# Three token tiles of the first attention head's projection, computed in the mLSTM's tail and in the lambda stage

**Trace summary.** The page is one execution under the profiler, slowest core; times in us unless marked ns, Lnnn a source line. Parts: engine busy times, 40 slices in busy tenths (PEclk is TensorE's granted clock), DMA queues, the critical chain, the costliest instruction groups (busy, mean ns, idle before and its releaser), DMA issues. The chain is left out here.

```text
span 4276.1 us, 83734 instructions
## 1 busy us (share of the span) xinstructions
PE 3680.5 (86%) x35496; PEld 2385.0 (56%) x35496; DVE 1632.4 (38%) x3984; ACT 923.0 (22%) x2150; POOL 221.0 (5%) x224
## 2 busy tenths in 40 slices
PE   4887878998799959999958878789886999599998
PEld 2674546666688724444336745466665886244443
DVE  1445535656532241111124545366665222411111
ACT  2222222333321110000022212233333210100000
POOL 0001100000000001111100011000000000011110
PEclk8998978999999979999979989789998999799999
DMA  5400100000032149999853010000001321599997
GB/s 229 178 6 19 35 31 22 20 19 4 3 131 69 52 178 364 391 395 397 327 233 140 5 36 34 19 18 20 19 4 35 108 67 45 218 378 397 393 393 298
DMA packets 86977, 612.54 MB, mean 143 GB/s; under 512 B 14133, under 2 KB 26421, under 8 KB 52293
## 3 DMA queue, kind: packets, MB, share of 16 engines
q1 hardware_dynamic: 74308, 584.02, 34.9%
q0 software_dynamic: 12288, 23.07, 2.5%
HBM read 581.33 MB, written 30.97 MB: 143 GB/s over the span
## 5 line engine op out<-in xcount | busy, mean ns | idle before, releaser
L2583 PE MATMUL ps<-expert_w,expert_xT 128*64 128x512 f32 x2048 | 458.0, 600 | 3.3 <-DVE expert_xT L2672 3.3
L2583 PEld LDWEIGHTS ps<-expert_w,expert_xT 128*64 128x64 f32 x2048 | 142.1, 138 | 288.7 <-issue 283.1
L1314 PE MATMUL ps<-merge_h_high,merge_w_high 128*128 128x320 f32 x768 | 261.7, 341 | 19.5 <-DVE merge_h_low L1378 19.5
L1007 PE MATMUL ps<-w_da,hT 128*128 128x384 f32 x640 | 228.8, 510 | 16.5 <-PEq L129 13.1
L1315 PE MATMUL ps<-merge_h_low,merge_w_high 128*128 128x320 f32 x768 | 239.6, 312 | 0.0
L1316 PE MATMUL ps<-merge_h_high,merge_w_low 128*128 128x320 f32 x768 | 239.2, 311 | 0.0
L2588 PE MATMUL ps<-expert_w,expert_xT 128*32 128x256 f32 x4096 | 234.3, 380 | 0.0
L2583 PE MATMUL ps<-expert_w,expert_hT_l 128*64 128x512 f32 x1024 | 226.8, 595 | 1.0 <-ACT expert_hT_l L2657 1.0
L1321 PE MATMUL ps<-yT,merge_w 128*128 128x320 f32 x768 | 222.1, 432 | 0.0
L1639 PE MATMUL ps<-hT,w_rw 128*128 128x320 f32 x640 | 216.5, 466 | 0.3
L2588 PEld LDWEIGHTS ps<-expert_w,expert_xT 128*32 128x32 f32 x4096 | 126.5, 110 | 128.8 <-issue 51.9
(11 more groups left out here) (424 smaller groups left out, 6420.4 us busy)
## 6 DMA issues: line engine op xcount, KB each, us to landing
expert_w<-in_w_expert SPq DMA_DIRECT2D x192, 2048.0 KB, 18.7
w_mod_ring<-in_w_mod SPq DMA_DIRECT2D x32, 1024.0 KB, 7.0
merge_w<-in_w_merge SPq DMA_DIRECT2D x48, 512.0 KB, 3.7
w_mod_first<-in_w_mod SPq DMA_DIRECT2D x8, 2048.0 KB, 13.6
w_ml<-in_w_ml SPq DMA_DIRECT2D x6, 2048.0 KB, 7.5
w_da<-in_w_da SPq DMA_DIRECT2D x8, 1536.0 KB, 6.7
w_rw<-in_w_rw SPq DMA_DIRECT2D x8, 1536.0 KB, 6.3
merge_w<-in_w_merge SPq DMA_DIRECT2D x48, 256.0 KB, 4.0
```

Of the source, the lines that this page charges most:

```text
L1007: m = nc.tensor.matmul(g.ps[:, bank_of(h, t), 0:3 * P], g.hT[:, k, tile(t)], w[:, k, :], start=k == 0, stop=k == KB - 1)
L1314: nc.tensor.matmul(bank, high[:, k], xh, start=q == 0 and k == 0, stop=False)
L2583: m = mm(g.ps[64 * n:64 * n + 64, bank, :], lhs, w[:, j, kk, 512 * n:512 * n + 512], start=first, stop=last)
```

**Old kernel.**

| what | value |
| --- | --- |
| time, median of 3 runs | 4272.42 us (4266.43 to 4279.12) |
| profiled execution, its own time | 4278.05 us |
| span of the profiled execution | 4276.1 us |
| mean granted TensorE clock | 0.926 |
| TensorE busy | 3680.5 us, 86% |
| VectorE busy | 1632.4 us, 38% |
| first head's projection, first layer | starts at 350.01 us, 28.78 us |
| first head's projection, second layer | starts at 2472.07 us, 27.60 us |

**Reference program.**

```python
def mixer(h, lp, lam_init, ctx):
    u = h @ lp['w_in']
    u_ml, u_da, u_rw, u_gate = split_sizes(u, (ML_PROJ, DA_PROJ, RW_PROJ, GATE_PROJ))
    ...
    y_ml, C1, n1, m1 = mlstm_branch(u_ml, ...)
    y_da, k_da, v_da = diff_attn_branch(u_da, lp, lam_init, rope, ck, cv)

def diff_attn_branch(u_da, lp, lam_init, rope, ck, cv):
    q, k, v = split_sizes(u_da, (DA_QK_W, DA_QK_W, DA_W))
    q = rms_norm(q.reshape(bsz, n, DA_HEADS, 2, DA_DQK), lp['da_qn_g'])
    k = rms_norm(k.reshape(bsz, n, DA_HEADS, 2, DA_DQK), lp['da_kn_g'])
    if rope is not None:
        q = apply_axial_rope(q, rope[0], rope[1])
        k = apply_axial_rope(k, rope[0], rope[1])
    ...
    lam = jnp.exp(jnp.sum(lq[0] * lk[0])) - jnp.exp(jnp.sum(lq[1] * lk[1])) + lam_init
    o = diff_attend(q, keys, vals, lam)
```

**Change tried.** Tile 0 and the first half of the blocks of tile 2 are projected after the mLSTM's last step, ahead of TensorE's last turn; the second half of tile 2 follows behind it. Tile 1 is projected in the lambda stage. The attention stage projects tiles 3 and 4 only, and its waits on the projection count from there.

```diff
@@ mlstm_heads, tensor
+                pe.wait_ge(g.w_da_loaded, pe.snap(l * (16 * H) + 16))
+                pe.wait_ge(st.prob_ready, H * NS)
+                project_da(nc, g, 0, 0, range(KB))
+                project_da(nc, g, 2, 2, range(KB // 2))
                 pe.wait_ge(st.y_taken, 2 * (H - 1))
                 turn_back(H - 1)
+                project_da(nc, g, 2, 2, range(KB // 2, KB))
...
+EARLY = 3
+
+
+def project_da(nc, g, t, bank, ks):
+
+    for k in ks:
+        m = nc.tensor.matmul(g.ps[:, bank, 0:3 * P], g.hT[:, k, tile(t)], g.w_da[:, k, :], start=k == 0, stop=k == KB - 1)
+    return m
...
@@ attention_heads, the lambda stage
+            @block.tensor
+            def _(pe):
+                project_da(nc, g, 1, 1, range(KB))
+
@@ attention_heads, sync
-                    sp.wait_ge(st.proj_ready, NT * (h + 1))
+                    sp.wait_ge(st.proj_ready, NT * (h + 1) - EARLY)
@@ attention_heads, tensor
-                    for k in range(4 * part, 4 * part + 4):
-                        m = nc.tensor.matmul(g.ps[:, bank_of(h, t), 0:3 * P], g.hT[:, k, tile(t)], w[:, k, :], start=k == 0, stop=k == KB - 1)
+                    m = project_da(nc, g, t, bank_of(h, t), range(4 * part, 4 * part + 4))
...
-                for t in range(NT):
+                for t in range(EARLY, NT):
                     project(0, t, 0)
                     project(0, t, 1)
@@ attention_heads, scalar
-                    act.wait_ge(st.proj_ready, NT * h + t + 1)
+                    if NT * h + t >= EARLY:
+                        act.wait_ge(st.proj_ready, NT * h + t + 1 - EARLY)
```

**Estimate beforehand.** The prediction took the attention stage to be bound by TensorE's projection. About 18 and 17 us removed, less 3 us a layer added, net about 15 a layer: 4272.4 - 30 = 4242 us, between 4233 and 4255.

**After the run.** Change in run time: -0.71%.

| | before | after |
| --- | --- | --- |
| time, median of 5 runs each | 4275.95 us (4266.43 to 4280.71) | 4243.78 us (4242.24 to 4248.44) |
| profiled execution, its own time | 4278.05 us | 4248.44 us |
| its span | 4276.1 us | 4246.5 us |
| mean granted TensorE clock | 0.926 | 0.930 |
| TensorE busy | 3680.5 us | 3672.5 us |

The ratio of the times is 0.9929, with a 95% interval of 0.9914 to 0.9944: about 30 us faster. The runs of before are the three of the table further up and two more beside the changed kernel.

The account below looks back on a forecast made before the run.

Parts of the forecast that it names:

- TensorE is idle for 8.7 us in the mLSTM's tail, and one and a half tiles fit there.: Before the turn-back in the mLSTM's tail: tile 0 and half of tile 2 fit TensorE's 8.7 us wait, taking 7.8 us.
- Three tiles less are worth 18 us in one layer and 17 in the other.: Attention stage's first projection: two tiles take 10.4 us where five took 28.8 and 27.6, removing about 18 and 17 us.
- The copies and norms of the early tiles just keep up.: Attention stage: copies and norms of three early tiles run under the two remaining tiles' 10.4 us projection and just keep up.
- The stages in front grow by 3 us a layer.: Tail and lambda stage: half of tile 2 pushes the barrier by 0.8 us, tile 1 adds 2 us; 3 us a layer.
- The lambda stage's tile: Tile 1, at 5.2 us a tile, ends the lambda stage near 351.8 instead of 348.9, 2 us more.
- The other half of tile 2: Behind the turn-back it ends near 345.5, against VectorE's 344.7, and pushes the barrier by 0.8 us.
- Everything behind moves up as it stands.: After the first head's projection: everything, weight loads included, follows the projection and moves up by the net gain, 15 us a layer.
- The strongest way to the other side: the moved tiles run at half clock, and eat the gain.: Moved tiles take 10.4 us each, stages end some 18 us later per layer; time near 4275 us; chance of slower 0.02.

**Why the prediction was right, and what it mis-sized.**

The main cause of the gain is that the first head's projection, which nothing covered, has left the attention stage for two stretches in which TensorE sat idle. That part of each layer, from TensorE's turn of the mLSTM's last output to its turn of the last token tile's queries and keys, went from 42.8 and 41.6 us to 27.0. Those 30.35 us account for the measured gain of about 30 (the ratio of the times is 0.9929); in a second pair of traces they are 28.8. It is the tiles, and not the clock by itself: with the same tiles projected early and all five projected once more in the attention stage, the clock stayed up, but that part of a layer took 42.9 and 42.7 us, as before. (That kernel was still 6 us faster over its runs, with an interval of 2 to 11; where these come from stays open.)

- *TensorE is idle for 8.7 us in the mLSTM's tail, and one and a half tiles fit there.* They took 7.91 us and ended 1 us before the data for the turn behind them came. VectorE's and GpSimd's chain beside them was not slowed: from the norm's first sum to its last product it was 5.30 us before (335.87 to 341.17) and 5.31 after (332.80 to 338.11).
- *Three tiles less are worth 18 us in one layer and 17 in the other.* It was 18.22 and 17.04. Five tiles at full clock take 26.06 us, as measured with the three tiles projected early and all five once more in the attention stage, and two take 10.56; so 15.5 us a layer are the tiles, and the other 2.7 and 1.5 us are the half clock with which the projection opened before.
- *The copies and norms of the early tiles just keep up.* They did: VectorE still waited 1.69 us for the last tile, and from the projection's end to the turn of that tile it was 6.16 us, 6.15 before. (The forecast calls the row at 384.94 the turn of the last keys; it is that of the queries, and the keys' weights follow at 385.01. No sum depends on it.)
- *The stages in front grow by 3 us a layer.* This is the term that was mis-sized: they grew by 2.4 and 2.5. The forecast's sums go by passes from one stage to the next of about 1.1 us, as they were before with VectorE last; behind TensorE's projection they were 0.86 and 0.71 us in both layers of the profiled execution. (In a second pair of traces the growth was 2.4 and 2.8, with one pass of 1.16.) The lambda stage's tile made up for 0.2 us of that: it took 5.40 us, where 5.2 was forecast. The other half of tile 2 ended 3.3 us after the start of the turn ahead of it, as forecast.
- *Everything behind moves up as it stands.* On the whole so: the spans differ by 29.6 us where the part in question differs by 30.35. But the stages behind aren't constant: the RWKV heads' stage, about 300 us behind and with the same instructions, took 380.8 to 390.5 us in the layers of the kernel before, the changed one and the one with tiles projected twice, at granted clocks of 0.97 to 0.93.
- *The strongest way to the other side: the moved tiles run at half clock, and eat the gain.* The clock did not fall: TensorE came to the tail from the mLSTM's last step at a granted clock of 1.00, had no gap of over 1.2 us between its matmuls from there to the end of the projection, in two traces, and stayed at 1.00. The danger was real, though. With one tile alone moved, into the lambda stage, TensorE came to it after the idle tail, the tile took 7.3 and 8.5 us instead of 5.4, and only 5.5 us of the 30 were won. With two tiles alone moved, into the tail, the clock fell in the lambda stage, three tiles took 17.1 and 18.1 us instead of 15.6, and the kernel took 4254.7 us.

These two runs say how the 30 us are made up: 20 come with the tail's tiles, and the lambda stage's tile adds 10, though by itself, behind an idle tail, a tile there wins 5.5. The two support each other by the clock: the granted clock was 1.00 in every stretch from the tail to the end of the projection when both were there; with the tail's tiles alone the projection opened at 0.50 behind a gap of 4.92 us, as it had in the kernel before behind one of 6.56 us.

The Trainium skill, page "TensorE: Matmul & The Clock Gate", Part 1, says that the throttled clock of 1.2 GHz is the default state, that sustained work releases it to 2.4 GHz, and that the same kernel opens with another number of slow matmuls from run to run. The traces agree: 0.50 behind those gaps and 1.00 where TensorE had kept working, and the first layer's projection of the kernel before took 28.78 us in one execution and 27.58 in another.

The forecast was 4242 us, and the time was 4243.78. That they lie 2 us apart is in part luck: the forecast took its 30 us off 4272.4, the median of three runs, where 20 later runs of the kernel before gave 4275.62, and single ones lie between 4262.42 and 4282.1. What the traces bear out is the gain and its terms: 35.3 us off the projection in the two layers, 4.9 added in front of it.

**What to carry to other kernels.**

Where an engine sits idle beside another engine's chain and starts a long piece of work right behind it, bring part of that work forward, and count what it lengthens: here 15.5 us of tiles left the path in each layer for 2.4 us of later stages. Fill neighbouring gaps together where you can: here the work in one kept TensorE's clock up for the next, and the second tile stretch was worth 10 us behind a filled gap and 5.5 behind an idle one. And compare landmarks of the part you changed, from one row to another, before you read a difference of 5 us in the total: a stage that wasn't touched can move by as much.

**What the runs showed of the hardware.**

- An unchanged stage differed by 10 us between executions, along with its granted clock: the RWKV heads' stage, where TensorE is busy for 91% in 6393 matmuls, took 380.8 us at 0.97 and 390.5 at 0.93, and TensorE's busy time in it grew by the same 10 us. Two such passes lie in every execution; the runs of the kernel before scatter from 4262.42 to 4282.1 us. How much of that scatter is this stage was not measured.
- The pass from one stage to the next, from the last instruction of the engine that ends last to the next one, took 1.13 and 1.08 us behind VectorE in the first layer of the kernel before, and 0.86 and 0.71 us behind TensorE's projection in that of the changed one. It isn't constant: with the same instructions in front, the first of the two was 1.16 us in one layer of the changed kernel's second trace.
